# Hymba layer with a mixture of experts, one core: three late shared jobs, alternating banks, a merge between loads

## The chip, the cores and the metric

The kernel runs on one core of one Trainium2 chip. The metric is the device time of one launch in microseconds. The profile is of one execution of its own. TensorE (PE) does the matmuls, VectorE (DVE), ScalarE (ACT) and GpSimd (POOL) the rest, SyncE (SP) issues most transfers; GpSimd issues the indirect ones and those that add in memory. All transfers run on the core's 16 DMA engines.

## The reference

One decoder layer over 1024 tokens of width 1024, in float32:

```
u = RMSNorm(x);  [B | C | h | q | k | v] = u @ W_in
y_c = B * causal_conv3(C * h)                          # 512 channels
y_a = window-128 attention, 8 heads of 64, 2 kv heads  # QK-norm, ALiBi, sinks
x1  = x + [RMSNorm(y_c) | RMSNorm(y_a)] @ W_out
xn  = RMSNorm(x1)
out = x1 + sum over a token's 8 experts of w_e * SwiGLU_e(xn) + SwiGLU_shared(xn)
```

The router takes a sigmoid of xn @ W_router (64 columns), adds a bias, keeps four of eight groups and the top 8 experts in them, and normalizes their weights. Each of the 64 experts, and the shared one, has matrices of 1024x256 (gate, up) and 256x1024 (down).

## The kernel before, in words

Tokens are worked on in eight tiles of 128 rows. All engines have one program each, written out by hand in order; semaphores tie them together.

**Front.** The function `front` runs `step(T, N, NN, B)` on every engine: attention of tile T, projection of the next tile N, loading of the one after (NN), and normalization and routing of the tile before (B). On TensorE a step has, at its end, p_v(T), router(B), the rest of project(N), t_y(T) (transposes of the mixer's output) and out_project(T). On ScalarE y_attn_square(T), sigmoid(B) (L1138) and y_attn_scale(T) stand in that order. On VectorE o_norm(T), route(B) (25 small instructions that begin with the sigmoid's result) and read_yT(T) (L1412), which out_project needs. On GpSimd a step is rsqrt_xn(B), store(B) of xn and x1 to memory (L571, L572), `scatter_slots(T.t - 2)`, and then rsqrt_ya(T), on which y_attn_scale waits. scatter_slots(t) writes eight times 128 pairs (token, weight) to a table in memory, by indirect transfers (L595). For t up to 4 it first waits until the shifted u of tile t + 3 has been loaded (`s_u_ld`), which happens in the middle of the same step.

**Shared jobs.** The shared expert is one job for each tile: gate and up (`gate_up`, 16 matmuls of 512 columns into a bank of psP), SiLU (ACT), a product with the up part (`h_mul`, DVE), two transposes (`t_h`), `read_h` (ACT), `down` (8 matmuls into banks 2 and 3 of psW), `read_shared` (DVE), `shared_out` (SP, a store to out). Six of them (NSH) stand between the front and the routed stage, written in between the last tile's attention, the router's bookkeeping and the making of the job table. That table is read back from memory (tabT, L631, `s_jobs_ld`), transposed (L1013), copied (`read_tab`), and then drives the first gathers (L649) and job transposes (`t_job`, L860).

**Routed stage.** The tokens of an expert are packed into blocks of 64, two blocks of which make a job; 79 jobs run here. Each takes weights from a ring of four slots of wts (SP loads them in order of experts). A job's result is added by two indirect transfers (L665): the first 64 rows into out, the other 64 into the copy of x1 in memory.

**End.** Two shared jobs (NLATE) run behind the routed ones. As soon as all adds have landed (`s_added`), SP loads for each late tile its rows of out and of x1 into ab (L502, L503), VectorE adds the two (L1710) and then the job's result (L1713), and SP stores the sum (L506). At the same time GpSimd adds, for the six early tiles, x1 to out in memory: three transfers that accumulate, 256 rows each (L695). The late tiles' rows of out begin as zeros, which SP writes early in the front from a row of zeros on two partitions (L405).

Of the kernel before, what the change touches and what calls it, by code (L numbers as in the profile page):

```python
# [16 lines left out]
ALU = mybir.AluOpType  # L17
# [17 lines left out]
def hymba_moe(nc, x, mix_norm_w, w_in, conv_w, q_norm_w, k_norm_w, sinks, conv_out_norm_w, attn_out_norm_w,  # L35
# [25 lines left out]
    NSH = NT - 2  # L61
    NLATE = NT - NSH
    LATE_SLOT = (NE + 1) % NSLOT
# [6 lines left out]
    with ExitStack() as ctx:  # L70
# [50 lines left out]
        def cut(words):  # L121
# [76 lines left out]
            [xT[1], xT[0]] + [w.rearrange("p (k n) -> p k n", k=KT) for w in  # L198
# [94 lines left out]
        ab_ld = [sem(f"ab_ld{b}") for b in range(2)]  # L293
# [19 lines left out]
        CD = 14  # L313
# [10 lines left out]
        TB, TL = tiles[-2:]  # L324

# [39 lines left out]
        def _(sp):  # L365
# [13 lines left out]
            sp.wait_ge(s_const_dve, 5)  # L379
# [56 lines left out]
            def shared_out(j):  # L436
                sp.wait_ge(s_y_ready, j + 1)
                sp.dma_start(out2[j * P:(j + 1) * P, :], ysb[:, j % 2]).then_inc(sh_st[j % 2], 16)
# [61 lines left out]
            for t in range(NLATE):  # L500
                r = slice((NSH + t) * P, (NSH + t + 1) * P)
# [5 lines left out]
            sp.wait_ge(s_merged, 8 * NSH)  # L507
# [5 lines left out]
        def _(pool):  # L513
# [72 lines left out]
            def scatter_slots(t):  # L586
# [3 lines left out]
                if t + 3 < NT:  # L590
                    pool.wait_ge(s_u_ld, 32 * (t + 4))
# [61 lines left out]
            def scatter(j, par, copies):  # L653
# [5 lines left out]
                for b in range(2):  # L659
                    pool.wait_ge(sh_st[b], 8 * NSH)  # L660
# [40 lines left out]
        def _(pe):  # L701
# [26 lines left out]
            def t_qk(T):  # L728
# [3 lines left out]
                nc.tensor.transpose(psP[:, (NGR * T.t + 4) % 2, 2 * P:3 * P], kn[:, :], ident[:, :]).then_inc(s_tqk, 1)  # L732
# [130 lines left out]
            def gate_up_late(t, ks):  # L863
                buf, ld = shared_place(NSH + t)
                if 0 in ks:
                    pe.wait_ge(ld, 16)
                    pe.wait_ge(gu_ld[LATE_SLOT], 32 * LATE_LOADS)
                w = wts[:, LATE_SLOT * SLOTW:LATE_SLOT * SLOTW + 2 * GUW].rearrange("p (m k f) -> p m k f", m=2, k=KT)
                for k in ks:
                    i = mm(psP[:, t, :].rearrange("p (m f) -> p m f", m=2), buf[:, k, :], w[:, :, k, :], k == 0,  # L870
# [4 lines left out]
            def t_h_late(j, t):  # L875
                pe.wait_ge(s_h_ready, j + (t + 1))
                for f in range(FT):
                    i = nc.tensor.transpose(psP[:, t, f * P:(f + 1) * P], hh[:, f * P:(f + 1) * P], ident[:, :])
                i.then_inc(s_th, 1)

            def down_late(j, t):
                pe.wait_ge(s_hT_ready, j + (t + 1))
                pe.wait_ge(dn_ld[LATE_SLOT], 16 * LATE_LOADS)
                if t == 0:
                    pe.wait_ge(s_y_ready, j)
                else:
                    pe.wait_ge(s_late, t)
                for n in range(2):
                    for f in range(FT):
                        o = LATE_SLOT * SLOTW + 2 * GUW + f * D + n * 512  # L890
                        i = mm(psW[:, 2 + n, :], hT[(t + 1) % 2][:, f, :], wts[:, o:o + 512], f == 0, f == FT - 1)
                i.then_inc(s_down, 1)

            def gate_up(j, ks=range(KT)):
# [6 lines left out]
                for k in ks:  # L901
                    i = mm(psP[:, j % 2, :].rearrange("p (m f) -> p m f", m=2), buf[:, k, :], w[:, :, k, :], k == 0,
# [22 lines left out]
            def down(j, ns=(0, 1)):  # L925
# [5 lines left out]
                for n in ns:  # L931
                    for f in range(FT):
                        o = 2 * GUW + f * D + n * 512
                        i = mm(psW[:, 2 + n, :], hT[(j + 1) % 2][:, f, :], wts[:, o:o + 512], f == 0, f == FT - 1)
# [38 lines left out]
            t_h(0, psP[:, 0, :])  # L973
# [11 lines left out]
            t_h(1, psP[:, 1, :])  # L985
# [17 lines left out]
            t_h(2, psP[:, 0, :])  # L1003
            down(1)
            gate_up(4)
            t_h(3, psP[:, 1, :])
            down(2, (0,))
# [733 lines left out]
```

## Time and profile before

| | us |
|---|---|
| median of 3 runs (lowest, highest) | 1512.93 (1512.02, 1515.63) |
| the profiled execution | 1514.99 |
| its span, first to last instruction | 1513.1 |
| PE busy in the span | 1474.8 |
| POOL / DVE / ACT busy | 681.6 / 665.8 / 297.2 |
| mean granted TensorE clock, share of 2.4 GHz | 0.994 |

Engines are called by the profile's short names in its rows. A line such as L1138 is a line of the kernel printed above. "idle before <-releaser" is how long an engine had nothing to do before an instruction, and what its wait ended with; "remote" stands for a releaser that the profile can't name, "issue" for time in which the engine waited for nothing that it shows. A busy PE is not a PE at its peak: matmuls are pipelined and their ends are modelled.

### The profile page before, as it was taken

To read this page: it belongs to the slowest core of one execution; us is meant where nothing else is said; L and a number is where in the kernel's file an instruction comes from. 1 tells how busy PE (TensorE), PEld (TensorE's weight loads), DVE (VectorE), ACT (ScalarE), POOL (GpSimd) and SP (SyncE) were. 2 spreads that over 40 slices of the span, in tenths; PEclk is the share of its full clock that TensorE was granted. 3 is DMA by queue.
4 is the path that set the end of the run, shared out by engine and by line. 5 is a ranking of instruction groups with operands and counts; after the bars stand their busy time and mean duration, and the time that the engine had idled before them with its cause. 6 is when DMAs were issued, how large, how long until landed. Compare 5 with 4: busy or idle time off the path is not lost.

```text
span 1513.1 us, 24183 instructions
## 1 busy us (share of the span) xinstructions
PE 1474.8 (97%) x6703; PEld 654.0 (43%) x6704; DVE 665.8 (44%) x888; ACT 297.2 (20%) x567; POOL 681.6 (45%) x634
## 2 busy tenths in 40 slices
PE   7999999999999999999999999999999999999994
PEld 3556556556455443333333333333333333333332
DVE  2444444444445534444444444444444444444441
ACT  1223323323223201111111111111111111111110
POOL 2010222122122615555566556655666556655661
PEclk9999999999999999999999999999999999999997
DMA  9411201202155559989998988888899898998927
GB/s 347 158 50 52 77 28 49 77 1 77 38 201 203 169 212 309 327 264 306 295 350 266 304 287 265 254 270 244 267 342 347 282 327 259 289 316 248 328 36 176
DMA packets 74571, 328.96 MB, mean 217 GB/s; under 512 B 15161, under 2 KB 16698, under 8 KB 48806
## 3 DMA queue, kind: packets, MB, share of 16 engines
q1 hardware_dynamic: 44438, 248.04, 44.1%
q0 software_dynamic: 30096, 80.45, 22.6%
q8 instruction: 20, 0.33, 0.1%
q14 instruction: 17, 0.14, 0.0%
HBM read 284.31 MB, written 65.11 MB: 231 GB/s over the span
## 4 chain that ended last, share of the span: by engine, by line
PE 88%; DVE 4%; DMA 3%; issue 2%; ACT 1%; POOL 1%; another core or an unknown queue 1%; SPq 0%; POOLq 0%; DVEq 0%; ACTq 0%
PE psP L703 50%; PE psW L703 29%; PE psT L860 5%; DMA area<-x_dram 1%; PE psW L922 1%; PE psW L754 1%; DMA wts<-in_w_in_dram 1%; ACT area L1093 0%; POOL slot_table L595 0%; DVE area L1371 0%; DVE st_s L1381 0%; DMA area<-u_dram 0%; PE psT L711 0%; PE psT L794 0%
## 5 line engine op out<-in xcount | busy, mean ns | idle before, releaser
L703 PE MATMUL psP<-wts,bias 128*64 (+1 forms) x1296 | 574.0, 595 | 0.0
L703 PE MATMUL psP<-area,bias 128*64 128x512 f32 x1264 | 559.4, 595 | 0.0
L703 PE MATMUL psW<-wts,area 128*64 (+2 forms) x1592 | 428.5, 594 | 8.7 <-DVE area L1412 7.2
L703 PEld LDWEIGHTS psP<-wts,bias 128*64 128x64 f32 (+1 forms) x1296 | 172.4, 138 | 335.2 <-issue 335.2
L665 POOL DMA_INDIRECT out_dram<-area,sidx x79 | 174.8, 2213 | 273.7 <-ACT area L1203 197.2
L703 PE MATMUL psP<-wts,area 128*128 128x512 f32 (+1 forms) x704 | 287.7, 560 | 5.8 <-DMA wts<-in_w_in_dram 4.4
L665 POOL DMA_INDIRECT x_dram<-area,sidx x79 | 253.0, 3202 | 24.1 <-issue 24.1
L703 PEld LDWEIGHTS psW<-wts,area 128*64 128x64 f32 (+1 forms) x1592 | 150.2, 148 | 259.0 <-issue 248.2
L1589 DVE COPY wts<-wts 128x2048 f32 x79 | 97.0, 1228 | 298.3 <-issue 298.3
L1581 DVE COPY area<-wts 128x4096 f32 x81 | 185.9, 2295 | 24.9 <-issue 20.2
L703 PEld LDWEIGHTS psP<-wts,area 128*128 128x128 f32 x704 | 131.4, 192 | 136.0 <-issue 126.9
L703 PEld LDWEIGHTS psP<-area,bias 128*64 128x64 f32 x1264 | 166.6, 137 | 0.0
L1183 ACT ACTIVATE dsq<-psP 128x256 f32<-128x256 f32 x87 | 33.5, 384 | 568.8 <-PE psP L703 568.8
L1203 ACT ACTIVATE area<-psW 128x1024 f32<-128x1024 f32 x79 | 80.9, 1024 | 253.6 <-PE psW L703 183.0
L1554 DVE SCALAR_TENSOR_TENSOR dsq<-dsq,area,psP 128x256 f32<-128x256 f32 x79 | 53.4, 676 | 174.7 <-ACT dsq L1183 174.7
L642 POOL DMA_INDIRECT area<-xn_dram,gidx x79 | 83.0, 1051 | 75.5 <-POOL gidx L639 65.2
L595 POOL DMA_INDIRECT slot_table<-pay,slot_i x64 | 64.8, 1013 | 113.7 <-DMA area<-u_dram 75.4
L1547 DVE COPY bias<-psT 128x1024 f32<-128x1024 f32 x81 | 98.7, 1218 | 3.4 <-PE psT L860 3.4
L860 PEld LDWEIGHTS psT<-ident,area 128*128 128x128 f32 x648 | 69.7, 141 | 65.1 <-issue 65.1
L860 PE MATMUL psT<-ident,area 128*128 128x128 f32 x648 | 88.5, 279 | 0.0
L528 POOL TENSOR_TENSOR st_q<-st_q,minus_half 128x10 f32<-128x10 f32 x8 | 15.8, 1969 | 97.9 <-DVE st_q L1263 97.9
L639 POOL COPY gidx<-area 128x1 int32 x79 | 53.7, 680 | 9.9 <-PE psT L860 9.9
(218 smaller groups left out, 821.0 us busy)
## 6 DMA issues: line engine op xcount, KB each, us to landing
wts<-in_w_exp_gate_dram SPq DMA_DIRECT2D x64, 1024.0 KB
wts<-in_w_exp_up_dram SPq DMA_DIRECT2D x64, 1024.0 KB
wts<-in_w_exp_down_dram SPq DMA_DIRECT2D x64, 1024.0 KB
wts<-in_w_in_dram SPq DMA_DIRECT2D x4, 2048.0 KB, 17.7
area<-in_x_dram SPq DMA_DIRECT2D x8, 512.0 KB, 3.3
wts<-in_w_out_dram SPq DMA_DIRECT2D x1, 4096.0 KB, 18.3
area<-u_dram SPq DMA_DIRECT2D x16, 256.0 KB, 2.8
xn_dram<-area POOLq DMA_DIRECT2D x8, 512.0 KB
```

The source lines that it names most:

```text
L595: pool.indirect_dma_start(out=table[:, :], out_offset=bass.IndirectOffsetOnAxis(ap=slot_i[:, n:n + 1], axis=0), in_=pay[:, t, j, :], in_of ...
L639: nc.gpsimd.tensor_copy(gidx[:, par:par + 1], tab_i[:, bass.ds(j - NSH, 1)]).then_inc(s_idx_cp, 1)
L642: pool.indirect_dma_start(out=xg[:, par], out_offset=None, in_=xn_dram[:, :], in_offset=bass.IndirectOffsetOnAxis(ap=gidx[:, par:par + 1], ...
L665: pool.indirect_dma_start(out=(out2, x1_dram)[b][:, :], out_offset=bass.IndirectOffsetOnAxis(ap=sidx[b][:, par:par + 1], axis=0), in_=ysb[ ...
L703: return nc.tensor.matmul(out_, lhsT, rhs, start=start, stop=stop)
L860: i = nc.tensor.transpose(psT[:, k, :], xg[:, par, k * P:(k + 1) * P], ident[:, :])
L1183: A(sg, psP[:, par, 0:FE], ACT.Silu).then_inc(s_silu, 1)
L1203: A(ysb[:, par], psW[:, 2:4, :].rearrange("p a n -> p (a n)"), ACT.Copy).then_inc(s_y_ready, 1)
L1547: V.tensor_copy(xT[par], psT[:, :, :]).then_inc(s_xT_ready, 1)
L1554: V.scalar_tensor_tensor(out=hh.rearrange("t (f p) -> t p f", f=FT), in0=sg.rearrange("t (p f) -> t p f", f=FT), scalar=w, in1=psP[:, par, ...
L1581: V.tensor_copy(gu_b[par].rearrange("p m k f -> p m (k f)"), wts[:, bass.ds((e % NSLOT) * SLOTW, 2 * GUW)].rearrange("p (m n) -> p m n", m ...
L1589: V.tensor_copy(dn_b, wts[:, bass.ds((e % NSLOT) * SLOTW + 2 * GUW, FT * D)]).then_inc(s_dn_copy, 1)
```

## The change

NSH goes from 6 to 5 and NLATE from 2 to 3: one shared job moves from before the routed stage to behind it. The three late jobs alternate between the two banks of psP and between two pairs of banks of psW. The merge in memory (now 5 tiles, in three transfers) waits until the first late tile's loads have landed, and the other two late tiles are loaded only when the merge has. VectorE takes the first late tile's sum before the third job's product. The zeros come from the 128 partitions of eq, which VectorE clears first. The wait for the shifted u in scatter_slots goes. TensorE's and VectorE's orders between front and routed stage are rewritten for five jobs; early jobs take their banks by side(j), so that the last of them lies on the side it lay on before. The rest of the diff renames banks and counts.

```
-    NSH = NT - 2
+    NSH = NT - 3
     NLATE = NT - NSH
+    MERGES = (NSH + 1) // 2
...
+        def side(j):
+            return (NSH - j) % 2
+        def k_bank(T):
+            return 1 - side(0) if T.t == NT - 1 else (NGR * T.t + NGR - 1) % 2
+        def late_bank(t):
+            return 2 * ((t + 1) % 2)
...
# SP, zeros
                 if T.t == 1:
-                    sp.dma_start(out2[NSH * P:NT * P, :].rearrange("(p q) (h n) -> p (q h) n", p=2, h=2),
-                                 bc(zrow[:, :].unsqueeze(1), [2, NLATE * P, DC])) \
+                    sp.wait_ge(s_const_dve, CD)
+                    sp.dma_start(out2[NSH * P:NT * P, :].rearrange("(p q) (h n) -> p (q h) n", p=P, h=2),
+                                 bc(eq.rearrange("p j e -> p (j e)").unsqueeze(1), [P, 2 * NLATE, DC])) \
                       .then_inc(s_zero_st, 16)
# SP, end
             for t in range(NLATE):
+                if t == 1:
+                    sp.wait_ge(s_merged, 16 * MERGES)
                 r = slice((NSH + t) * P, (NSH + t + 1) * P)
                 sp.dma_start(ab[:, t, 0], out2[r, :]).then_inc(ab_ld[t], 16)
                 sp.dma_start(ab[:, t, 1], x1_dram[r, :]).then_inc(ab_ld[t], 16)
...
# GpSimd, scatter_slots
-                if t + 3 < NT:
-                    pool.wait_ge(s_u_ld, 32 * (t + 4))
                 pool.wait_ge(s_slots, N_SL * (t + 1))
# GpSimd, end
-            rows = 2 * P
-            for a in range(NSH * P // rows):
-                pool.dma_start(out2[a * rows:(a + 1) * rows, :].rearrange("(p r) n -> p (r n)", r=2),
-                               x1_dram[a * rows:(a + 1) * rows, :].rearrange("(p r) n -> p (r n)", r=2),
+            pool.wait_ge(ab_ld[0], 32)
+            for a in range(MERGES):
+                r = slice(2 * a * P, min(2 * a + 2, NSH) * P)
+                pool.dma_start(out2[r, :].rearrange("(p r) n -> p (r n)", r=2),
+                               x1_dram[r, :].rearrange("(p r) n -> p (r n)", r=2),
                                accum_op=ALU.add, max_dma_last_dim=8192).then_inc(s_merged, 16)
# TensorE, late jobs
                     pe.wait_ge(gu_ld[LATE_SLOT], 32 * LATE_LOADS)
+                    if t >= 2:
+                        pe.wait_ge(s_hT_ready, n + (NSH + t - 1))
...
-                if t == 0:
-                    pe.wait_ge(s_y_ready, j)
-                else:
-                    pe.wait_ge(s_late, t)
+                pe.wait_ge(s_y_ready, j)
+                if t >= 2:
+                    pe.wait_ge(s_late, t - 1)
...
-                        i = mm(psW[:, 2 + n, :], hT[(t + 1) % 2][:, f, :], wts[:, o:o + 512], f == 0, f == FT - 1)
+                        i = mm(psW[:, late_bank(t) + n, :], hT[(t + 1) % 2][:, f, :], wts[:, o:o + 512], f == 0, f == FT - 1)
# TensorE, before the routed stage
             down(1)
-            gate_up(4)
-            t_h(3, psP[:, 1, :])
-            down(2, (0,))
+            gate_up(4, range(0, 4))
+            pe.wait_ge(s_n_jobs, 4)
+            counts = pair_counts(pe, 0)
+            gate_up(4, range(4, KT))
...
             i.then_inc(s_tab_t, 1)
-            down(2, (1,))
-            gate_up(5, range(0, 3))
-            pe.wait_ge(s_n_jobs, 4)
-            counts = pair_counts(pe, 0)
-            gate_up(5, range(3, KT))
-            t_h(4, psP[:, 0, :])
+            t_h(3, psP[:, side(3), :])
+            down(2)
+            t_h(4, psP[:, side(4), :])
             down(3)
             t_job(NSH, 0, 1)
-            t_h(5, psP[:, 1, :])
-            down(4)
             t_job(NSH + 1, 1, 1)
# TensorE, behind the routed stage
-            gate_up_late(1, range(0, 2))
-            t_h_late(n + NSH, 0)
-            gate_up_late(1, range(2, KT))
-            down_late(n + NSH, 0)
-            t_h_late(n + NSH, 1)
-            down_late(n + NSH, 1)
+            for t in range(1, NLATE):
+                gate_up_late(t, range(0, 2))
+                t_h_late(n + NSH, t - 1)
+                gate_up_late(t, range(2, KT))
+                down_late(n + NSH, t - 1)
+            t_h_late(n + NSH, NLATE - 1)
+            down_late(n + NSH, NLATE - 1)
# VectorE
+                V.memset(eq[:, :, :], 0.0).then_inc(s_const_dve, 1)
...
                 carry(dve)
+                if T.t == 0:
+                    dve.wait_ge(s_zero_st, 16)
                 V.max(tops[:, :], addr[:, :]).then_inc(s_slots, 1)
...
-            h_mul(3, 1, one_col[:, 0:1])
-            read_shared(1, 1)
-            dve.wait_ge(dn_ld[0], 16)
-            V.tensor_copy(dn_b, wts[:, 2 * GUW:2 * GUW + FT * D]).then_inc(s_dn_copy, 1)
+            h_mul(3, side(3), one_col[:, 0:1])
+            read_shared(1, side(1))
+            h_mul(4, side(4), one_col[:, 0:1])
+            read_tab()
+            read_shared(2, side(2))
             dve.wait_ge(s_gu, 3)
             dve.wait_ge(s_xnT_st, 16 * NT)
             copy_gu(0, 0)
-            h_mul(4, 0, one_col[:, 0:1])
-            read_tab()
-            read_shared(2, 0)
-            h_mul(5, 1, one_col[:, 0:1])
-            read_shared(3, 1)
             read_xT(NSH, 0)
-            read_shared(4, 0)
+            read_shared(3, side(3))
+            dve.wait_ge(dn_ld[0], 16)
+            V.tensor_copy(dn_b, wts[:, 2 * GUW:2 * GUW + FT * D]).then_inc(s_dn_copy, 1)
             read_xT(NSH + 1, 1)
...
-            for t in range(NLATE):
-                h_mul(less_2 + (NSH + 2 + t), t, one_col[:, 0:1])
-            for t in range(NLATE):
+            def late_out(t):
                 dve.wait_ge(ab_ld[t], 32)
...
+            for t in range(NLATE):
+                h_mul(less_2 + (NSH + 2 + t), t % 2, one_col[:, 0:1])
+                if t:
+                    late_out(t - 1)
+            late_out(NLATE - 1)
```

## Rows read from the trace of the kernel before

**Rows 1.** Busy time by stage: window, length, each engine's busy, clock, DMA share, GB/s.

```profile
core 0: us, PE busy (x) PEld busy (x) DVE busy (x) ACT busy (x) POOL busy (x), PEclk, DMA share, GB/s
...
544.60:1467.10 922.50, 922.50 (x4573) 349.14 (x4574) 421.65 (x317) 139.07 (x234) 543.36 (x467) 1.00 0.88 283
1467.10:1513.10 46.00, 26.28 (x78) 11.34 (x78) 10.89 (x9) 3.97 (x7) 12.59 (x11) 0.83 0.63 151
```

**Rows 2.** Waits of TensorE: who waited for whom, total us, times, longest.

```profile
PE psW L703 <- DVE area L1412: 7.2, 4, 2.1
...
PE psW L1013 <- DMA tabT<-slot_table,jobrow_i: 0.3, 1, 0.3
```

**Rows 3.** Timeline of ScalarE, the sigmoid in tiles 1, 4 and 7: start, duration.

```profile
133.09 0.22 ACT L1138 ACTIVATE sc<-psW 128x64 f32<-128x64 f32 x1
...
307.64 1.28 ACT L1138 ACT_TABLE_LOAD   x1
311.87 0.22 ACT L1138 ACTIVATE sc<-psW 128x64 f32<-128x64 f32 x1 [2.95 <-remote]
...
499.20 0.23 ACT L1138 ACTIVATE sc<-psW 128x64 f32<-128x64 f32 x1 [1.13 <-PE psW L703]
```

**Rows 4.** Timeline of GpSimd in tile 4's step: a store, first and last scatter.

```profile
280.73 0.57 POOL L572 DMA_DIRECT2D x_dram<-area  x1
...
300.13 1.35 POOL L595 DMA_INDIRECT slot_table<-pay,slot_i  x1 [18.83 <-DMA area<-u_dram]
...
309.54 0.96 POOL L595 DMA_INDIRECT slot_table<-pay,slot_i  x1 [0.30 <-issue]
```

**Rows 5.** Busy time by stage, behind the wait in tile 2.

```profile
200.00:209.00 9.00, 8.99 (x19) 4.00 (x20) 2.95 (x8) 0.00 (x0) 2.51 (x2) 0.81 0.01 2
```

**Rows 6.** Timeline of TensorE, the output projection of tile 2.

```profile
200.01 8.83 PE L703 MATMUL psW<-wts,area 128*128 128x512 f32 x16 [2.07 <-DVE area L1412]
```

**Rows 7.** Chain of waits at the seam and before the end: start, duration, what.

```profile
523.26 2.42 DMA tabT<-slot_table,jobrow_i
...
525.73 0.63 PE psW L1013 x3
...
528.08 6.87 PE psP L703 x16
...
535.16 3.45 PE psW L703 x8
...
543.68 0.87 PE psT L860 x8
...
1480.37 2.53 DMA x_dram<-area,sidx
```

**Rows 8.** Timeline of all engines after the last scatter-add.

```profile
1483.51 2.67 POOL L695 DMA_DIRECT2D out_dram<-x_dram  x3 [1.72 <-DMA x_dram<-area,sidx]
...
1487.57 1.23 DVE L1710 TENSOR_TENSOR area<-area 128x1024 f32<-128x1024 f32 x1 [0.39 <-DMA area<-x_dram]
...
1490.97 3.67 PE L703 MATMUL psW<-wts,area 128*128 128x512 f32 x8 [1.26 <-DVE area L1713]
```

**Rows 9.** Transfers by queue: 1482 to 1513, then 1484 to 1487, then 1502.5 to 1506.

```profile
q0 software_dynamic: 512, 3.15, 50.4%
q1 hardware_dynamic: 864, 3.15, 27.6%
...
q1 hardware_dynamic: 290, 1.08, 95.9%
...
q0 software_dynamic: 85, 0.70, 95.4%
```

**Rows 10.** The late tiles' stores: duration ns, first and last start; time to landing.

```profile
L506 SPq DMA_DIRECT2D out_dram<-area x2: 338/341/344, 1490.9 to 1504.0; - x2
...
DMA to landing us min/median/max: 4.9/10.9/16.9
```

**Rows 11.** Transfers from 74 to 104, while the zeros are written.

```profile
DMA packets 361, 0.75 MB, mean 25 GB/s; under 512 B 0, under 2 KB 0, under 8 KB 360
```

**Rows 12.** Timeline of VectorE, its first instruction behind the constants.

```profile
28.48 0.69 DVE L1310 TENSOR_TENSOR area<-area 128x512 f32<-128x512 f32 x1 [7.18 <-ACT area L1080]
```

More of the change, by code:

```diff
@@ L197, in hymba_moe @@
         xT_shared = [uT] + [area[:, o:o + D].rearrange("p (k n) -> p k n", k=KT) for o in (gates_at, gates_at + 2 * DC)] + \
-            [xT[1], xT[0]] + [w.rearrange("p (k n) -> p k n", k=KT) for w in
+            [xT[0], xT[1]] + [w.rearrange("p (k n) -> p k n", k=KT) for w in
                               (area[:, 2 * D:3 * D], convw[:, :, :].rearrange("p a n -> p (a n)")[:, 0:D], ffnw[:, :])]
@@ L292, in hymba_moe @@
         s_late_st = sem("late_st")
-        ab_ld = [sem(f"ab_ld{b}") for b in range(2)]
+        ab_ld = [sem(f"ab_ld{t}") for t in range(NLATE)]
         s_jobs_ld = sem("jobs_ld")
@@ L312, in hymba_moe @@
         N_SL = 5
-        CD = 14
+        CD = 15
         tiles = [Tile(t) for t in range(NT)]
@@ L377, in _ @@
             load_x(tiles[2])
-            sp.wait_ge(s_const_dve, 5)
+            sp.wait_ge(s_const_dve, 6)
             width = NE * ROW // (4 * P)
@@ L437, in shared_out @@
                 sp.wait_ge(s_y_ready, j + 1)
-                sp.dma_start(out2[j * P:(j + 1) * P, :], ysb[:, j % 2]).then_inc(sh_st[j % 2], 16)
+                sp.dma_start(out2[j * P:(j + 1) * P, :], ysb[:, side(j)]).then_inc(sh_st[side(j)], 16)
             sp.wait_ge(s_xnT_st, 16 * (NT - 2))
@@ L506, in _ @@
                 sp.dma_start(out2[(NSH + t) * P:(NSH + t + 1) * P, :], ab[:, t, 1]).then_inc(s_late_st, 16)
-            sp.wait_ge(s_merged, 8 * NSH)
+            sp.wait_ge(s_merged, 16 * MERGES)
             sp.wait_ge(s_late_st, 16 * NLATE)
@@ L659, in scatter @@
                 for b in range(2):
-                    pool.wait_ge(sh_st[b], 8 * NSH)
+                    pool.wait_ge(sh_st[b], 16 * ((NSH + b) // 2))
                 for b in range(2):
@@ L972, in _ @@
             gate_up(1, range(3, 4))
-            t_h(0, psP[:, 0, :])
+            t_h(0, psP[:, side(0), :])
             t_y(TL)
@@ L984, in _ @@
             gate_up(2, range(6, KT))
-            t_h(1, psP[:, 1, :])
+            t_h(1, psP[:, side(1), :])
             pe.wait_ge(s_x1_ready, NT)
@@ L1197, in read_y @@
                 if static:
-                    act.wait_ge(sh_st[0], 8 * NSH)
-                    act.wait_ge(sh_st[1], 8 * NSH)
+                    for b in range(2):
+                        act.wait_ge(sh_st[b], 16 * ((NSH + b) // 2))
                 else:
@@ L1212, in _ @@
             act.wait_ge(s_tqk, NT)
-            silu(0, 0)
+            silu(0, side(0))
             y_attn_square(TL)
@@ L1218, in _ @@
             x1_square(TL)
-            silu(1, 1)
+            silu(1, side(1))
             read_xn(TL)
@@ L1222, in _ @@
             read_h(1)
-            silu(2, 0)
+            silu(2, side(2))
             for j in range(3, NSH):
-                silu(j, j % 2)
+                silu(j, side(j))
                 read_h(j - 1)
@@ L1273, in constants @@
                 V.memset(eo_bf[:, :], 0.0).then_inc(s_const_dve, 1)
-                dve.wait_ge(s_const_dve, 7)
+                dve.wait_ge(s_const_dve, 8)
                 V.tensor_copy(eo_bf[0:1, :], eo_i[0:1, :]).then_inc(s_const_dve, 1)
@@ L1600, in _ @@
             o_norm(TL)
-            h_mul(0, 0, one_col[:, 0:1])
+            h_mul(0, side(0), one_col[:, 0:1])
             y_attn_rms(TL)
@@ L1609, in _ @@
             xn_scale(TL)
-            h_mul(1, 1, one_col[:, 0:1])
+            h_mul(1, side(1), one_col[:, 0:1])
             route(TL)
@@ L1622, in _ @@
             V.tensor_copy(nb_row[:, :], bc(nb2[:, 1:2], [NE, P])).then_inc(s_post, 1)
-            h_mul(2, 0, one_col[:, 0:1])
-            read_shared(0, 0)
+            h_mul(2, side(2), one_col[:, 0:1])
+            read_shared(0, side(0))
             dve.wait_ge(s_txn, NT)
@@ L1686, in _ @@
             h_mul(NSH, 0, tab_w[:, 0:1])
-            read_shared(NSH - 1, (NSH - 1) % 2)
+            read_shared(NSH - 1, side(NSH - 1))
             read_xT(NSH + 2, 0)
@@ L1712, in _ @@
                 dve.wait_ge(s_down, less_2 + (NSH + 3 + t))
-                V.tensor_tensor(ab[:, t, 1], psW[:, 2:4, :].rearrange("p a n -> p (a n)"), ab[:, t, 0], ALU.add) \
+                V.tensor_tensor(ab[:, t, 1], psW[:, late_bank(t):late_bank(t) + 2, :].rearrange("p a n -> p (a n)"), ab[:, t, 0], ALU.add) \
                  .then_inc(s_late, 1)
+            for t in range(NLATE):
[3 more added lines that the diff above has]
+            late_out(NLATE - 1)
 _INS = ["x", "mix_norm_w", "w_in", "conv_w", "q_norm_w", "k_norm_w", "sinks", "conv_out_norm_w", "attn_out_norm_w",
```

20 lines of the change are left out of this document (10 added, 10 removed).

## The prediction

> **What bounds the kernel now.** I read the table of busy time by stage first, because one share for the whole span would mix three different kernels [rows 1]. In the routed stage TensorE is busy for all of 922.5 us, so nothing but its own work counts there, and the change leaves that work alone. In the last 46 us it is idle for 19.7: there something else is late. TensorE's own view of waits then names what it lost in the front in one row: four waits on the copy of line 1412, together 7.2 us [rows 2]. The chain of waits shows the seam between front and routed stage, and the last scatter-add, which lands at 1482.9 (1480.37 + 2.53) [rows 7]; from there the kernel still needs 30.2 us, with the DMA engines at work.
>
> So the change touches three places: the four waits in the front, the seam that loses a shared job, and the end, which gains one and gets another order of transfers. All sums are against the profiled execution: span 1513.1, whole 1514.99 us. The median of the runs is 1512.93, 2.1 us lower; the differences are carried over to it.
>
> **Front: the wait on line 1412.** That copy (read_yT) follows route(B) on VectorE, which waits for the sigmoid on ScalarE. In tile 1 the sigmoid starts at 133.09 with no idle time before it. In tile 4 the table load ends at 308.92 (307.64 + 1.28), yet the sigmoid starts at 311.87, 2.95 us late, and the releaser is one that the profile can't name [rows 3]. What runs just then in tiles 2 to 6, and not in tile 1, is GpSimd's scatter of slots: eight instructions, the first at 300.13 after a wait of 18.83 us for the shifted u, the last at 309.54, through at 310.50 [rows 4]. The change deletes exactly that wait for u. The scatter then starts behind the store of x1, whose issue ends at 281.30 (280.73 + 0.57), and takes its 10.4 us (300.13 to 310.50) until about 292, 16 us before the sigmoid is due. Behind it on GpSimd's queue stands only the rsqrt for y_attn, which then runs as soon as its input is there. If the sigmoid's delay belongs to the scatter, all four waits go: 7.2 us. In tile 2 the same wait also cost clock: over 200 to 209 the mean granted clock is 0.81 of 2.4 GHz, so part of that stretch was granted 1.2 GHz [rows 5], and the 16 matmuls behind the wait of 2.07 take 8.83 us [rows 6] where another 16 of that shape take 6.87 [rows 7]: 2.0 more. Bounds: nothing to 9.2, and below nothing if the earlier scatter delays softmax by the same 2.95 in each of five tiles, 15 lost at most. I take 9.2, since the tile that has no scatter has no delay. Against it stands the last tile, also beside a scatter: its sigmoid at 499.20 waits only 1.13 us, and for its own matmul [rows 3].
>
> The Trainium skill, in "ScalarE: Activation LUTs", section "What ACT_TABLE_LOAD costs", gives a switch of tables as 1283 ns for the load and some 1380 ns for a drain on top. By that rule a gap after the load is the price of the switch, stays where it is, and the sum is without the 9.2. The rows have the 1.28 us load, and in tile 1 no gap behind it, so the trace agrees with the load and not with a drain behind it.
>
> **Seam.** One shared job leaves the static part: gate and up (16 matmuls, 6.87), two transposes (0.2, a quarter of the job transposes' 0.87), down (8 matmuls, 3.45), together 10.5 us of TensorE [rows 7]. The job table's landing at 525.68 (523.26 + 2.42) doesn't move: it comes from the last tile's slots, the scatters and the indirect loads, none of them changed. Before, two transposes and half a down (1.7) lay in front of it, and TensorE waited 0.3 [rows 2]; now nothing does, and it waits 2.2. From the end of the table's transposes at 526.36 (525.73 + 0.63) the new order is: transposes 0.2, down(2) 3.45, transposes 0.2, a wait of about 1.0 (down(3) needs read_shared(2), a copy like the adds of 1.23 [rows 8]), down(3) 3.45, job transposes 0.87, a wait of about 1.3 (read_xT, the same size of copy, frees the bank), 0.87. That is 11.4 us: the loop starts at 537.8 in place of 544.55 (543.68 + 0.87), 6.7 us earlier. VectorE's moved copies (gu and dn_b) fall between 531 and 540, ahead of nothing that TensorE asks for before 544. SP keeps its order, with two shared_out fewer behind shared_xT(7). The first gathers can be issued once the table is read, and are asked for at 534.8 and 536.9; that they have landed by then the trace doesn't show. Before, they were used without a wait, the second at 543.68. With nothing sooner the gain falls to nothing; with no new wait at all it is the job's 10.5. I take 6.7, because 8 us lie between the table's transposes and the first use. The three new waits may lower the clock as one of the four front waits did: a quarter of 2.0, 0.5.
>
> **End.** With T0 = 1482.9 the kernel before ends at T0 + 30.2. There everything is issued at once, and the engines are full: over 31 us, 3.15 MB of merges take 50.4% of all sixteen engines (15.6 us), and 3.15 MB of loads and stores 27.6% (8.6, so 1.43 for one of the six) [rows 9]. Now five tiles are merged, 13.0 us, and the order is a chain. The first tile's loads are there at T0 + 4.6 (the add on VectorE waits for them until 1487.57) [rows 8]. GpSimd takes 0.6 from release to issue (1482.90 to 1483.51) [rows 8]. How long until merge packets move when nothing else does isn't shown: at most 3.5, since from 1484 to 1487 the loads' queue held 95.9% of the engines [rows 9]; at least nothing. I take 1.2, because the last scatter-add needed only 2.53 from issue to landing, data and all [rows 7]. Then 13.0, and 0.6 from the last byte to the semaphore (1487.0 to 1487.57): T0 + 20.0. SP then issues tiles 1 and 2 (behind its new wait stand these loads and the store of tile 0, which goes out after them; behind GpSimd's stand only the merges); the first is there 4.6 later, the second 2 x 1.43 after that: T0 + 27.5. Two adds of 1.23: T0 + 30.0. The last store took 4.9 with merges beside it [rows 10]; alone it lies between 1.43 and 4.9, and I take 4.0. From the landing at 1508.9 to the end there are 4.2. So T0 + 38.2: 8.0 more.
>
> The third late job costs nothing here. TensorE ended 18 us before the span did, at 1494.6 (1490.97 + 3.67); 10.5 more, less the wait of 1.26 that the second pair of banks removes [rows 8], is T0 + 21, and its result is wanted at T0 + 28.8. Were that cover gone, TensorE would hold the end at T0 + 30, as it was.
>
> **Zeros.** The fill from two partitions ran at 25 GB/s [rows 11], some 42 us for 1.05 MB. TensorE's view has no wait on it, so I price its going at nothing. The new memset, one operand and 512 columns, costs VectorE no more than the 0.69 of a product of two, and lies before 7.18 us in which it idles [rows 12]; with that cover gone it costs those 0.69. Nor does the wait on s_zero_st hold anything: it comes a whole step behind the fill's issue.
>
> **Sum.** -7.2 - 2.0 - 6.7 + 0.5 + 8.0 = -7.4: 1507.6 for the profiled execution, 1505.5 for the median.
>
> **Rivals.**
> - The gap stays (18%). The sigmoid's delay doesn't hang on the scatter, and the four waits remain. For it: the last tile's scatter delayed nothing, and no view names the releaser. Against it: tile 1. Time: 1505.5 + 9.2 = 1514.7, no change. The skill's rule on table switches, above, would come out here.
> - The cover at the seam is gone (13%). The gathers come too late for the shorter static part, say by 4 us of its 11.4, so the gain there is 2.6. For it: 8 us is all they have, beside the stores of shared results. Against it: nothing waited for them before. Time: 1509.6.
> - The chain at the end is dear (9%). Merges with no other traffic don't keep the engines full, each engine waiting for its reads. Place: between the first late loads and the other two. Price: at half the pace 26 us in place of 13, so 1518.5; it makes the kernel slower by over 0.3% from 24.9 us on (13.0 + 7.4 + 4.5). For it: the merges' first 3.5 us without a packet. Against it: over 1502.5 to 1506, nearly alone, they held 95.4% of the engines and moved 0.70 MB, 201 GB/s [rows 9].
>
> **How the numbers follow.** The forecast has 60%, and 1502 to 1509.5 as its own range: the end may cost 2.3 more by the late packets, the seam may give 3.8 more. A measurement of this kernel can't tell less than about 0.3%, 4.5 us, from nothing. Faster by more than that: 54 from the forecast, 5 from the second rival, 2 from the first, 61%. Slower: 8 from the third, and 2 from the first where its end is dear too, 10%. The rest, 29%, is the same. The range for 8 in 10 runs from 1502 to 1516: it takes in both milder rivals and leaves out most of the third.
>
> **What would show it.** Right: no wait on the copy of line 1412 in TensorE's view, the sigmoid of tiles 2 to 6 directly behind its table load, the slot scatters of tiles 2 to 6 about 19 us earlier; short waits between the table's landing and the first routed job, which starts some 12 us after the landing; SP waiting about 15 us for the merges, and 38 us from the last scatter-add to the end. Wrong in the front if a sigmoid still waits for the unnamed releaser; wrong at the seam if job transposes wait for a gather; wrong at the end if the merges take over 16 us from issue to landing.

## The result and the profile after

The changed kernel has a median of 1503.7 us over 5 runs (1501.91 to 1506.34), beside 1515.63 us for the kernel before in the same session: a ratio of 0.9931, 95% interval 0.9913 to 0.9948. The profiled execution took 1503.7 us, with a span of 1501.9 (before 1514.99 and 1513.1): 11.2 us less, where the sum said 7.4; the forecast for the median was 1505.5. The experiments show that 9 of these 11 are a stall that the kernel before has on some chips and not on others.

All rows in this section are of the kernel after. Its waits of TensorE over the whole span (who waited for whom, total us, times, longest), the answer to [rows 2]: no row has the copy that follows route, now line 1426.

```profile
PE psP L718 <- issue: 2.5, 2, 1.4
PE psT L875 <- DVE bias L1563: 1.4, 1, 1.4
PE psW L718 <- DVE area L1587: 1.2, 1, 1.2
...
PE psW L1030 <- DMA tabT<-slot_table,jobrow_i: 0.2, 1, 0.2
```

ScalarE's timeline in tile 4, the answer to [rows 3]. The sigmoid follows its table load at once:

```profile
303.76 1.28 ACT L1151 ACT_TABLE_LOAD   x1
305.05 0.22 ACT L1151 ACTIVATE sc<-psW 128x64 f32<-128x64 f32 x1
```

GpSimd's timeline there, for [rows 4]: the scatter stands right behind the store of x1, 22 us sooner than before.

```profile
276.94 0.57 POOL L588 DMA_DIRECT2D x_dram<-area  x1
277.81 1.03 POOL L609 DMA_INDIRECT slot_table<-pay,slot_i  x1 [0.30 <-issue]
```

TensorE's timeline in tile 2, for [rows 6]: the same 16 matmuls, no wait ahead of them, 1.8 us less.

```profile
198.02 7.03 PE L718 MATMUL psW<-wts,area 128*128 128x512 f32 x16
```

Busy time by stage (columns as in [rows 1]): the stretch that answers to [rows 5], the routed stage, the last 46 us. The granted clock is 1.0 of 2.4 GHz where it was 0.81. In the 922.5 us from its start the routed stage gets through as many matmuls as before (4572, before 4573).

```profile
198.00:207.00 9.00, 9.00 (x35) 4.85 (x34) 3.68 (x10) 2.46 (x5) 2.51 (x2) 1.00 0.01 2
...
527.78:1450.30 922.52, 922.52 (x4572) 349.28 (x4572) 420.94 (x316) 139.25 (x234) 541.67 (x467) 1.00 0.88 284
1455.90:1501.90 46.00, 31.34 (x84) 13.34 (x80) 10.50 (x10) 3.33 (x7) 9.51 (x10) 0.89 0.64 171
```

The chain of waits at the seam (start, duration, what), for [rows 7]. The table lands at 513.89 and the loop starts at 527.78. In between stand three stalls of TensorE: 1.2 for read_shared and 1.4 for the copy to xT (by its waits above; the chain shows the two copies themselves, 1.24 each), and 1.14 of "issue".

```profile
511.45 2.44 DMA tabT<-slot_table,jobrow_i
...
513.94 0.63 PE psW L1030 x3
514.56 0.22 PE psP L938 x2
514.78 3.45 PE psW L718 x8
...
518.25 1.24 DVE area L1587
...
519.63 3.67 PE psW L718 x8
523.30 0.89 PE psT L875 x8
...
524.21 1.24 DVE bias L1563
...
525.58 1.06 PE psT L875 x8
526.64 1.14 issue
527.78 4.50 PE psP L718 x19
```

The chain at the end, for [rows 7, 8]. T0 is now 1466.51 (1463.99 + 2.52). One link waits for the other: loads of the first late tile, merges, loads of the other two, the adds.

```profile
1463.99 2.52 DMA x_dram<-area,sidx
...
1467.05 4.14 DMA area<-x_dram
...
1471.48 1.17 POOL out_dram L710 x2
1472.65 14.07 DMA out_dram<-x_dram
...
1488.06 8.38 DMA area<-x_dram
...
1496.47 1.24 DVE area L1723
...
1497.73 1.22 DVE area L1726
```

Its stores, the answer to [rows 10]: the last one takes 2.6 us to land.

```profile
L522 SPq DMA_DIRECT2D out_dram<-area x3: 332/338/468, 1488.5 to 1499.0; - x3
...
DMA to landing us min/median/max: 2.6/5.0/8.6
```

### The profile page after: what moved, and what is told of

It reads as the page before. It is cut to its first block, busy times and chain, and to the rows that moved or that the text cites. A ratio compares the mean times of both kernels' runs of the same rounds, so it can differ in the third digit from the quotient of the medians.

```text
span 1501.9 us, 24187 instructions
## 1 busy us (share of the span) xinstructions
PE 1472.5 (98%) x6703; PEld 654.0 (44%) x6704; DVE 667.8 (44%) x890; ACT 298.1 (20%) x567; POOL 675.6 (45%) x634
## 4 chain that ended last, share of the span: by engine, by line
PE 93%; DMA 3%; DVE 1%; issue 1%; POOL 1%; SPq 0%; ACT 0%; POOLq 0%; DVEq 0%; ACTq 0%
PE psP L718 54%; PE psW L718 30%; PE psT L875 5%; PE psW L938 1%; DMA out_dram<-x_dram 1%; PE psW L769 1%; DMA area<-x_dram 1%; DMA wts<-in_w_in_dram 1%; PE psT L809 0%; POOL slot_table L609 0%; PE psT L795 0%; PE psT L726 0%; DVE area L1444 0%; PE psW L746 0%; POOL x_dram L679 0%
## 5 line engine op out<-in xcount | busy, mean ns | idle before, releaser
L544 POOL TENSOR_TENSOR st_y<-st_y,minus_half 128x1 f32<-128x1 f32 x16 | 8.9, 555 | 182.5 <-DVE st_y L1276 182.5
```

Of the source, the lines that this page charges most:

```text
L544: nc.gpsimd.tensor_tensor(out_, in_, minus_half[:, 0:n], ALU.pow).then_inc(sem_, 1)
```

## The experiments

E1 to E4 ran on one chip, E5 to E8 on a second, E9 to E11 on a third, E12 on a fourth. Each of the four was used in one session only, so that a difference between chips could also be one between sessions. Edits are shortened where `...` stands.

**E1, the front alone.** The kernel before without its wait for u:

```
 def scatter_slots(t):
-    if t + 3 < NT:
-        pool.wait_ge(s_u_ld, 32 * (t + 4))
     pool.wait_ge(s_slots, N_SL * (t + 1))
```

> The kernel before with one edit alone: the scatter of slots no longer waits for the shifted u. Theory (the whole front gain hangs on this wait): the four waits of TensorE on the copy behind route go, the granted clock stays at 1.0 in tile 2, and the last slot scatter of the front comes 9 to 10 us sooner; as seam and end are those of before, the whole gain is 9 to 10 us, 1515 to about 1505.5. The table's first indirect load still takes 3.0 us on GpSimd, since VectorE's two copies still run beside it. Rival (the gap is the table switch, or belongs to another part of the change): the gap of 2.95 us ahead of the sigmoid stays, and the time with it, within 2 us of before.

Measured: 1505.87 us beside 1515.3, ratio 0.9933 (0.9908 to 0.9958). TensorE has no wait on the copy. So on this chip the front is worth 9.4 us alone, as the theory said.

**E2, the rsqrt ahead of the scatter.** The kernel before, two calls swapped:

```
+    rsqrt_ya(T)
     if T.t >= 2:
         scatter_slots(T.t - 2)
-    rsqrt_ya(T)
```

> The kernel before, its wait for u kept, but the rsqrt for y_attn goes ahead of the slot scatter on GpSimd's queue. Now the scatter runs from about 308.4 to 319 in tile 4, right beside sigmoid and route. Theory A (a scatter that issues beside it holds up the sigmoid): the sigmoid is late again, by up to the scatter's 10.4 us, and the kernel gets no faster. Theory B (the sigmoid is late because the rsqrt behind the scatter is late): the sigmoid follows its table load at once, the four waits of TensorE shrink or go; gain 7 to 9 us, less what the rsqrt for q and k, now behind the scatter, costs.

Measured: 1510.51 us, ratio 0.9967 (0.9954 to 0.998), half the gain. ScalarE's timeline in tile 4, with the scatter now from 307.4 to 317.4: the sigmoid is on time, but the copy of k and v waits for a releaser without a name until the scatter is over. TensorE's projection for it ends at 315.30, and its semaphore update is recorded at 317.40.

```profile
307.68 0.22 ACT L1138 ACTIVATE sc<-psW 128x64 f32<-128x64 f32 x1
...
317.50 0.47 ACT L1080 ACTIVATE kv_sb<-psP,st_x 128x256 f32<-128x256 f32 x1 [5.75 <-remote]
```

Taken alone, the sigmoid speaks for theory B. The second row doesn't: the gap has moved to another instruction that waits for TensorE. And TensorE still waits 3.2 us for the copy of line 1412, in five tiles.

**E3, the late rsqrt alone.** The kernel after, no scatter near, one wait more on GpSimd:

```
+    if T.t >= 2:
+        pool.wait_ge(s_proj, NGR * (T.t + 1) + 4)
     rsqrt_ya(T)
```

> The kernel after, with no scatter beside the sigmoid; in tiles 2 to 6 the rsqrt for y_attn alone is held back on GpSimd, until TensorE is through with the q columns of the next tile, some 4.3 us behind the router's last matmul. Theory A (it is the scatter): the sigmoid stays directly behind its table load, t_y comes later but is hidden behind route, and the time stays that of after, within 2 us. Theory B (it is the late rsqrt): the sigmoid of tiles 2 to 6 starts some 0.7 us behind the rsqrt, about 4.5 us late, the waits of TensorE on the copy behind route are back at 2 to 4 us each, and the kernel loses 8 to 16 us.

Measured: 1502.84 us, no loss against after's 1503.7. ScalarE in tile 4: the scale waits for GpSimd's late rsqrt, the sigmoid does not.

```profile
303.23 1.28 ACT L1153 ACT_TABLE_LOAD   x1
304.52 0.22 ACT L1153 ACTIVATE sc<-psW 128x64 f32<-128x64 f32 x1
308.49 0.72 ACT L1139 ACTIVATE area<-area,st_y 128x512 f32<-128x512 f32 x1 [3.75 <-POOL st_y L544]
```

Theory B falls. What the kernel before and E1 to E3 have in common: where GpSimd's scatter runs beside it, a release (a semaphore update) by TensorE comes late; which one, depends on where the scatter lies. The traces record the updates. In tile 4 of the kernel before the router's last matmul ends at 307.78, by the profile's model, and its update comes at 311.85. In the kernel after, where the scatter is over by then, it comes 0.02 us behind the matmul. There the scatter delays the release of the attention scores instead, by 1.0 us in each of tiles 2 to 6, and the front is shorter all the same.

**E4, VectorE's copies early.** The kernel after, with two copies back where the kernel before has them:

```
     read_shared(1, side(1))
+    V.tensor_copy(dn_b, wts[:, 2 * GUW:2 * GUW + FT * D]) ...   # its wait moves with it
+    copy_gu(0, 0)                                               # its two waits too
     h_mul(4, side(4), one_col[:, 0:1])
     read_tab()
     read_shared(2, side(2))
-    copy_gu(0, 0)
     read_xT(NSH, 0)
     read_shared(3, side(3))
-    V.tensor_copy(dn_b, wts[:, 2 * GUW:2 * GUW + FT * D]) ...
```

> The kernel after, with VectorE's copies of dn_b (1.22 us) and of the first gate and up (2.29 us) put where the kernel before has them: ahead of h_mul(4), beside GpSimd's issue of the table's two indirect loads. Theory (a large copy in SBUF on VectorE holds up GpSimd's issue of an indirect load): the first of the two takes 3.0 us on GpSimd in place of 1.04, the table lands 2 us later, and the loop starts up to 2 us later, less what the copies no longer hold up behind the table. Rival (the 3.0 us of before had another cause): it stays at 1.04, the landing does not move, and the loop starts at the same time or sooner, by up to 1.4 us that the bias copy no longer waits for.

Measured: 1505.69 us; the table lands at 515.20, 1.3 later. The timelines of GpSimd and VectorE, first in E4, then in the kernel before: the first indirect load ends no sooner than the large copy.

```profile
509.96 2.47 POOL L645 DMA_INDIRECT tabT<-slot_table,jobrow_i  x1 [2.00 <-DMA slot_table<-pay,slot_i]
...
510.02 2.29 DVE L1597 COPY area<-wts 128x4096 f32 x1 [0.33 <-issue]
```

```profile
519.75 2.29 DVE L1581 COPY area<-wts 128x4096 f32 x1 [0.72 <-issue]
...
519.95 3.00 POOL L631 DMA_INDIRECT tabT<-slot_table,jobrow_i  x1 [2.00 <-DMA slot_table<-pay,slot_i]
```

In the kernel after, with no copy beside it, that load takes 1.04. In E1 the copy lies beside the second of the two loads, and there it is the second that takes 3.03 (the first 1.37, where the theory of E1 said 3.0 for the first). The theory of E4 holds, with less than it gave: 2.47 for the load in place of 3.0, and 1.3 for the landing in place of 2.

**E5, everything at once.** The kernel after without its two new waits at the end:

```
-    pool.wait_ge(ab_ld[0], 32)        # GpSimd, ahead of the merges
-    if t == 1:                        # SP, ahead of tiles 1 and 2
-        sp.wait_ge(s_merged, 16 * MERGES)
```

> The kernel after, without its two new waits at the end: merges and all three late tiles' loads are issued at once behind the last scatter-add (T0), as the kernel before does it. Theory (the chain loads, merges, loads, stores costs 5 us because its links stand idle one for another): with everything in flight the engines' time sets the end; 13.0 us of merges and nine transfers of 1.43 are 25.9 us of all engines where before had 24.2 in 30.2, so the span ends near T0 + 32, 3.5 us sooner than after's T0 + 35.4: about 1499. Rival (order, not the chain: loads that share the engines with merges are late, and three stores come out after that): the last add and store come no sooner than now, T0 + 35 or later, and the time is that of after or up to 3 us longer.

Measured: 1498.84 us, ratio 0.9951 (0.9938 to 0.9965), on a chip where the kernel before takes 1505.93. Its chain ends so:

```profile
1463.67 2.53 DMA x_dram<-area,sidx
...
1468.66 20.94 DMA area<-x_dram
...
1489.62 1.24 DVE area L1720
```

T0 is 1466.20 and the span 1495.1: T0 + 28.9, where after has T0 + 35.4. The theory's direction holds; its 32 was 3 too many, for a reason told below.

**E6, only GpSimd's wait away.**

```
-    pool.wait_ge(ab_ld[0], 32)        # GpSimd, ahead of the merges
```

> The kernel after, without GpSimd's wait for the first late tile's loads; the wait of SyncE on the merges stays. The merges are issued 0.6 us behind T0 and not 5.0 behind it, and share the engines with two loads (2.9 us). Theory: merges end near T0 + 18 and not T0 + 20.2, and all that follows moves with them: the end at T0 + 33, 2 to 2.5 us sooner. Rival (the first link costs nothing, because the first loads slow the merges as much as they now delay them): T0 + 35.

Measured: 1501.43 us, ratio 0.997 (0.9957 to 0.9983). T0 is 1466.16, SyncE is released at T0 + 18.2, the span is 1499.3, T0 + 33.1. So the first link costs 2.3 us and the second the other 4.2.

**E7, the seam in another order.**

```
-    down(3)                           # TensorE
     t_job(NSH, 0, 1)
+    down(3)
     t_job(NSH + 1, 1, 1)
-    copy_gu(0, 0)                     # VectorE
+    e = dve.value_load(ringB_i[0:1, 0:1], ...)
+    loaded(gu_ld, e, 32)
     read_xT(NSH, 0)
+    V.tensor_copy(gu_b[0]..., wts[...]) ...
```

> The kernel after, with the first routed job's transposes put ahead of down(3) on TensorE, and on VectorE the copy to xT ahead of the copy of gate and up, whose register loads come before both. Theory (the three waits of 1.2, 1.4 and 1.1 us stand there because down(3) is used up before the waits begin): TensorE waits some 1.5 us for the first gather, and down(3) then covers the copies and the register loads; the loop starts 2.5 us sooner, near 525.3 by the clock of after's trace. Rival (the gather is the later one, landing at 522 or beyond): 0.5 us or nothing, and a wait on the gather of 3 us or more stands in TensorE's view. If the 1.1 us of issue are no register loads behind a wait, that stays.

Measured: 1503.08 us. The loop starts 13.8 us behind the table's landing (513.62 to 527.41), after's 13.9. TensorE's timeline: now both job transposes wait for their gather.

```profile
520.50 1.09 PE L875 MATMUL psT<-ident,area 128*128 128x128 f32 x8 [2.34 <-DMA area<-xn_dram,area]
...
525.29 1.09 PE L875 MATMUL psT<-ident,area 128*128 128x128 f32 x8 [0.26 <-DMA area<-xn_dram,area]
527.41 0.64 PE L718 MATMUL psP<-wts,bias 128*64 x1 [1.03 <-issue]
```

The rival wins: the second gather lands at 525.24, 11.6 us behind the table. In the kernel after it is used at 525.58, 11.7 behind the table, so it was only just covered. The issue of 1 us stays.

**E8, zeros from two partitions.** The kernel after with the fill of before; 1.57 MB in place of 1.05, for three tiles:

```
-    bc(eq.rearrange("p j e -> p (j e)").unsqueeze(1), [P, 2 * NLATE, DC])
+    bc(zrow[:, :].unsqueeze(1), [2, NLATE * P, DC])
...                                    # out2 in two parts; the waits around the fill go
```

> The kernel after, with the zeros of the late tiles' rows stored from two partitions as before has it (1.57 MB now, 63 us at 25 GB/s), and without VectorE's wait on that store, since its source is no longer overwritten. Theory: the fill hides behind the front in either form, and the time stays within 1 us of after. Rival (the slow fill holds up u's shift or the loads of x in tiles 1 and 2): waits of some us in TensorE's view between 75 and 200, and a kernel slower by as much.

Measured: 1521.61 us, 1.0103 (1.0087 to 1.0118) of the kernel before. I had this wrong. The waits of VectorE and of TensorE between 100 and 160: VectorE waits for u, and what stands behind that on its queue comes late, up to TensorE's transposes in t_y.

```profile
DVE area L1330 <- DMA area<-u_dram: 26.7, 1, 26.7
...
PE psT L794 <- issue: 14.3, 1, 14.3
```

The fill was issued at 70 and needs 63 us at the rate of [rows 11]. Beside it the store of x1 takes 15.5 us to land; SP's next load of x, issued behind that, takes 5.0 us to issue in place of 0.3; and the store of u, issued 7 us later than in the kernel after, takes 15.6 to land where the median of the eight is 2.1. For TensorE's 14.3 us the profile names no releaser; the chain of waits runs from these stores over VectorE and ScalarE to the copy ahead of the output projection.

**E9 and E12, the kernel before again; E10, the kernel after again.** No edits. The kernel before had taken 1515 beside E1 to E4 and 1506 beside E5 to E8.

> The kernel before, unchanged, for a second trace of it. Its time was 1515 us beside the runs E1 to E4 and 1506 beside E5 to E8, so it has two levels 9 us apart, on different chips; 9 us is also what its wait ahead of the slot scatter cost. Theory: the two levels differ in the late releases alone: at 1515 the sigmoid of tiles 2 to 6 waits up to 3 us for a TensorE semaphore that comes 2 to 4 us late, at 1506 it follows its table load at once and TensorE has no wait on the copy behind route. Rival: they differ in something else (the pace of the routed stage, the loads), and the gaps of 2 to 3 us stand in both. At a time of 1515 this run can only repeat the trace that is there.

> The kernel after, unchanged, beside the kernel before on the same chip. Theory (after has one level): 1502 to 1504, whichever level before has; so the change gains 11 to 12 us where before is at 1515, and 2 to 4 us, no more than seam and table less the chain at the end, where it is at 1506. Rival: after has two levels as well and keeps its distance of 11 us.

> The kernel before once more, unchanged, on a chip of this call. Theory: at a time near 1515 its sigmoids of tiles 2 to 6 wait and TensorE loses some 7 us on the copy behind route, as in the two traces that there are; at a time near 1506, as beside E5 to E8, these waits are gone and the last slot scatter ends near 508, as in E1. Rival: at 1506 the waits on the copy stand as before and the 9 us are missing elsewhere. If the time is 1515 the question stays open.

Measured: E9 1514.26 us; E10, on the same chip, 1503.84, ratio 0.9927 (0.9913 to 0.9942); E12, one execution, 1504.65. Line 1138 (table load and sigmoid) in tiles 2 to 6, how long ScalarE sat idle before it (us, times). First E9:

```profile
  remote: 10.6, 5
```

TensorE's wait on the copy in E9, as in [rows 2]:

```profile
PE psW L703 <- DVE area L1412: 7.1, 5, 2.1
```

And ScalarE's idle time ahead of line 1138 in E12:

```profile
  remote: 1.8, 2
  issue: 1.1, 1
```

In E12 TensorE has no wait on the copy, and the last slot scatter ends at 508.6, as in E1 (508.0). The scatter still runs beside the router there, and lasts its 10.4 us; but the sigmoid comes at most 1.2 us late, which the work behind it hides. The router's release, where it was recorded, comes 1.3 to 2.3 us behind its matmul there, in the two traces at 1515 us 1.7 to 4.3. So the two levels of the kernel before differ in the size of the late releases. Why one chip has more than another is open. Whether the kernel after has two levels wasn't tested: it never ran unchanged on a chip where the kernel before takes 1506.

**E11, all together.** E5's end, E7's seam, and the load of the last shared xT moved behind the last shared store:

```
...                                    # E5's and E7's edits
-    shared_xT(7)
     for j in range(3, NSH - 1):
         shared_out(j)
...
     shared_out(NSH - 1)
+    shared_xT(7)
```

> The kernel after with three edits: merges and loads at the end all at once (as E5), the seam's order of E7, and the load of the last shared xT, which shared the DMA engines with the first two gathers from 520 on, put behind the last shared store. Theory: the end gives 6.5 us (T0 + 28.9), the second gather lands up to 1.5 us sooner (0.5 MB less beside 1 MB of gathers at 200 GB/s and more), and the loop starts 1 to 2 us sooner than after's 13.9 us behind the table's landing: 1495 to 1497. Rival (the seam is bound by the gathers' own pace): only the 6.5 us, 1497 to 1499.

Measured: 1498.13 us, ratio 0.9892 (0.9876 to 0.9908), 5.7 us under E10 on the same chip. The loop starts 13.4 us behind the landing: the second gather, which lands at 525.5, no longer leaves TensorE idle, but its queue passes that wait only then, and 0.94 us of issue follow all the same; and the first gather lands 4.4 us behind its issue. And the table itself lands 0.5 us later behind the last scatter than in the kernel after (6.3, after 5.8), so that the loop starts where it did, at 527.66 (after 527.78). E5's edit alone (1498.84, on another chip) does as well within what the runs can tell. The rival wins at the seam.

## Why the prediction was right, and where its steps were not

Against the profiled execution the sum fell 3.8 us short: 0.6 in the front, 2.0 at the table's landing and 2.8 at the end came on top, 1.2 at the seam and 0.4 in the routed stage were missing.

**Front: right.** It gave 9.2; the last slot scatter ends 9.8 us sooner (the table's landing moved by 11.8, of which the load beside the copies is 2.0). E1 gives it alone. The reason was right as far as it went: the delay does belong to the scatter. How, the prediction left open: it is not that the sigmoid waits for the rsqrt behind the scatter (E3); TensorE's release comes late beside it. Why it does, no run shows. The prediction's own counterexample stands: the last tile of [rows 3] has a scatter beside it and no late release, so it is not any scatter. The rival of the table switch falls: the sigmoid stands 0.01 us behind its load. The drain of some 1380 ns on top of the load, which the Trainium skill gives in "ScalarE: Activation LUTs", section "What ACT_TABLE_LOAD costs", is not seen here.

What the prediction could not know is that this term is one of a chip. In E12 the last slot scatter of the kernel before ends at 508.6, after's at 508.1: there the term would be 0.5 and not 9.8. On the chip of E7, where the kernel before takes 1506, E7 itself, whose seam came out like after's, took 0.9978 (0.9968 to 0.9989) of that time: an estimate for the change there is 0.2%, not 0.7%. So it was luck in part that the forecast came true: the kernel before took 1515 where it was tried.

**"The job table's landing doesn't move": wrong by 2.0.** The moved copies were priced where they went and not where they left. In the kernel before they ran beside the table's first indirect load, and E4 shows that they hold it up. The Trainium skill, in "DMA: Bandwidth & Descriptors", section "SWDGE vs HWDGE vs iDMA", says that GpSimd writes the descriptors of such a transfer to SBUF, and that VectorE locks it out of that while it works in a two-port mode. A load that ends with the copy, 2.47 in place of 1.04, agrees; the mode itself no row shows.

**Seam: 5.0 in place of 6.2.** The loop starts 13.89 us behind the landing (before 18.87), not 12.1. The waits of 1.0 and 1.3 came, as 1.2 and 1.4. The 2.2 ahead of the table shrank to 0.2, as the table came sooner still; this lies ahead of the landing and is not in the 13.89. Not foreseen was the 1.14 of issue: behind the last wait TensorE's queue has only 1.06 us of transposes left, and ahead of the loop's first matmul the trace has two loads of registers from ring_i on it (L1042, L1043), from 525.83 to 527.07. In the kernel before the same two ran from 541.39 to 542.75, while TensorE was at work until 544.55, and there is no such gap. The cover of the second gather was 0.1 us by E7's landing behind the table, 0.4 by the last update of the gather's semaphore in after's own trace, at 525.16. So the second rival was close to true, and it was luck that its price hid behind the two waits. The clock's 0.5 came to nothing that the chain shows.

**End: 5.2 in place of 8.0, by two errors that partly cancel.** The chain came as written up to the merges: merges issued at T0 + 5.0 (5.2 given), SyncE released at T0 + 20.2 (20.0). Tile 1's loads were there 4.7 later (4.6 given), but tile 2's 5.1 behind those in place of 2.9, so that its add began at T0 + 30.0 and not at 27.5. The prediction let the store of tile 0 go out after them at no cost to them; it was issued right behind them, at 1488.5, and landed at 1497.1. By the prediction's own 1.43 for such a transfer that is an estimate of 1.4 of these 2.5; the rest stays open. And the last 8.2 us were 2.9: the store landed in 2.6, and the span ended 0.3 behind it. The third late job cost nothing, as written: its last matmul ended at T0 + 21.2 (21 given).

The step that failed is "from the landing at 1508.9 to the end there are 4.2", carried over to a store with no merges before it. The 4.2 were not the store's. Line 695, the merges, in E12, as in the kernel before (first and last issue; to landing):

```profile
L695 POOL DMA_DIRECT2D out_dram<-x_dram x3: 948/1216/1495, 1474.0 to 1475.2; - x3
...
DMA to landing us min/median/max: 11.6/17.5/22.5
```

The last merge lands at 1497.7 (1475.2 + 22.5), and the span ends at 1502.9, 5.2 behind it. In the kernel before it is 1484.7 + 23.2 = 1507.9 and 1513.1, again 5.2, and in E1, E2 and E9 as well. What stands in between is an instruction of GpSimd at its program's end, a DRAIN (duration ns; start), first in the kernel before, then in the kernel after:

```profile
L70 POOLq DRAIN  x1: 28503/28503/28503, 1484.3 to 1484.3; - x1
```

```profile
L71 POOLq DRAIN  x1: 19347/19347/19347, 1472.3 to 1472.3; - x1
```

In the kernel before it lasts until 1512.8, 4.9 us behind the last merge's landing, and the span ends 0.2 later. In the kernel after it lasts until 1491.6, again 4.9 behind the landing, but the stores are not out by then, and the span ends 0.3 behind the last of them. So the kernel before ended with its merges, not with its stores; in the kernel after and in E5 (merges landed at 1488.4) those 5 us are hidden beside the stores. This is why E5 beat its theory too, whose 32 was scaled from the 30.2 us of before. Why the DRAIN lasts 4.9 us beyond the landing no run shows.

E5 and E6 settle what the new order is worth: it costs 6.5 us. Three late tiles with everything at once end at T0 + 28.9, sooner than two did at 30.2, since the merges, by which the two ended, are one tile shorter. The third late job gained 5.0 at the seam and would have gained 1.3 more at the end; the two waits cost 6.5, as much as both.

**Zeros: right, but asked for the wrong case.** The fill of two tiles hid, as the missing wait said. But three tiles' zeros from two partitions would have cost some 17 us (E8: 1519.1 against 1501.9), so the edit was needed by the third late tile. The Trainium skill, "DMA: Bandwidth & Descriptors", section "Why a DMA increments its semaphore by 16 and not by 1", has the rule: the number of engines is the largest up to 16 that divides the slowest dimension on both sides, here two. The trace agrees: in the stretch of [rows 11] the loads' and stores' queue kept 12.1% of the sixteen engines busy, which is 1.9 of them, and in the kernel after 1.57 MB of zeros from 128 partitions landed in 6.5 us.

## What to carry to other kernels

A stall whose releaser the profile can't name may belong to the chip; measure the kernel before on a second chip too before a gain is put down to an edit. When transfers are put into a chain, the engines' idle time between links must be summed as well, and the plain order with everything in flight belongs among the runs. When an instruction is moved, ask whom it held up where it stood, and find the one thing that the span's end follows.

## What the runs showed that was not expected

- Beside GpSimd's indirect scatters the router's semaphore update came 1.7 to 4.3 us behind its last matmul (ScalarE idle for 11 us in five tiles) in two traces of the kernel before, and 1.3 to 2.3 in a third, on another chip. Without a scatter beside it, in the kernel after, it came 0.02 behind.
- GpSimd's last DRAIN ended 4.9 us behind the landing of the last accumulating merge in all 14 traces. In the five with the end of the kernel before, the span ended 0.2 behind that DRAIN; in the other nine, 0.3 behind the last plain store.
- A copy of 128x4096 in SBUF on VectorE stretched GpSimd's issue of an indirect load from 1.0 to between 2.5 and 3.1 us.
- The merges alone, over 12 us, held all sixteen engines and moved 208 GB/s (kernel after, 1474 to 1486):

```profile
DMA packets 340, 2.49 MB, mean 208 GB/s; under 512 B 36, under 2 KB 36, under 8 KB 36
...
q0 software_dynamic: 340, 2.49, 100.9%
```
